# Block attention by pairs of heads, woven into the convolution's units, and a new order of the first transfers

## What was changed

1. `STREAM` is reordered: conv and gnsa now come straight after qkv0, then qmem and memkv. The four conv units of chunk c are woven into pair c of block attention.
2. Block attention takes both heads of a pair at once: scores, turns and values as in `forgetting`, with the banks of `z_tiles`; one branch br after the other. h = 2c + br.
3. The compressed branch takes both heads at once: `kcmp` and `vcmp` are laid out in blocks with zeros between, set by VectorE's memsets.
4. Results: VectorE copies attention's bank 5 to `q_t` (chunk c, whose queries are done), and the convolution writes `mixed`; `gnsa` multiplies `q_t` by its sigmoid and adds to `mixed` (two operations).
5. SP transfers the strips (448 KB each) before the load of unit conv + 4c + 7; GpSimd no longer copies queries. The mem transfer follows conv and attention.
6. The start: SP transfers `hot`, the weights of unit 0, then x; ScalarE's queue takes `rel`, `vec` and the small constants; the large constants follow after four high parts of x. ScalarE makes the high parts of x itself with the gain as scale, and the squares; VectorE makes the low part of unit 0, copies the bias table and adds the squares in PSUM (bank 5). The rows of the bias table are expanded between units 12 and 44.

```diff
 STREAM = [
-    ("qkv0", 20, K8), ("qmem", 8, K8), ("memkv", 16, K8), ("gnsa", 8, K8), ("conv", 32, K8),
+    ("qkv0", 20, K8), ("conv", 32, K8), ("gnsa", 8, K8), ("qmem", 8, K8), ("memkv", 16, K8),
...
@@ sync
+            eng.dma_start(hot[:, :], hot_d).then_inc(sem("rel_in"), 16)
+            load(0)
             for c in range(0, NCH, 2):
                 eng.dma_start(x[:, c:c + 2, :], x_t[:, c:c + 2, :]).then_inc(sem(f"x_in{c // 2}"), 16)
...
+                if conv0 + 7 <= v < conv0 + 32 and (v - conv0) % 4 == 3:
+                    c = (v - conv0 - 7) // 4
+                    eng.wait_ge(sem("n_cadded"), c + 1)
+                    eng.wait_ge(sem("n_biased"), 16 * c + 16)
+                    head_strips(c + 1)
...
@@ tensor, nsa
+                def score(c, br, p, i):
+                    r = slice(64 * p, 64 * p + 64)
+                    return mm(tile(p, 3 - i), q_t[r, c, i * P:(i + 1) * P], kk[r, 2 * br + c // 4, 0:(i + 1) * P],
+                              start=True, stop=True, skip_group_check=True)
...
+                def turn(c, br, p):
+                    h = 2 * c + br
+                    eng.wait_ge(sem("n_scaled"), 8 * h + 4 * p + 4)
...
+                cmp_scores(0)
+                for c in range(NCH):
+                    for br in range(2):
+                        first, second = conv_unit(4 * c + 2 * br), conv_unit(4 * c + 2 * br + 1)
+                        advance(first, 6)
+                        scores(c, br)
+                        if br == 1:
+                            cmp_values(c)
+                        advance(first)
+                        advance(second, 8)
+                        turn(c, br, 0)
+                        advance(second, 8)
+                        turn(c, br, 1)
+                        advance(second)
+                        values(c, br)
+                        if br == 0:
+                            cmp_turn(c)
+                        elif c + 1 < NCH:
+                            cmp_scores(c + 1)
...
@@ scalar, nsa
+                for c in range(NCH):
+                    for br in range(2):
+                        h = 2 * c + br
+                        exps(h, 0)
+                        if br == 0:
+                            cmp_exp(c)
+                        exps(h, 1)
+                        ahead("conv", 0, 2 * h, 4)
+                        if br == 0:
+                            conv_gate(c)
+                        copies(h)
+                        ahead("conv", 0, 2 * h + 1, 4)
+                        if br == 0:
+                            conv_factor(c)
+                            cmp_copy(c)
+                        else:
+                            conv_sigmoid(c)
...
@@ vector, nsa
+                def conv_product(c):
+                    wait("conv_taken_odd", 2 * c + 1)
+                    wait("unit_done", u + 4 * c + 3)
+                    eng.tensor_tensor(cu[:, 2:S + 2], act_t[0][:, :], bank[6][:, :], ALU.mult)\
+                        .then_inc(sem("conv_taken_even"), 1)
...
+                for c in range(NCH):
+                    cmp_bias(c)
+                    if c:
+                        out(c - 1)
+                    bias(2 * c, 0)
+                    cmp_low(c)
+                    bias(2 * c, 1)
+                    scale(2 * c, 0)
+                    scale(2 * c, 1)
+                    cmp_scale(c)
+                    if c:
+                        conv_end(c - 1)
+                    bias(2 * c + 1, 0)
+                    bias(2 * c + 1, 1)
+                    conv_product(c)
+                    scale(2 * c + 1, 0)
+                    scale(2 * c + 1, 1)
+                    if c:
+                        wait("conv_done", c)
+                    conv_taps(c)
...
@@ scalar, ffn(0)
+                    eng.wait_ge(sem("vec_in"), 16)
+                    for k in range(NCH):
+                        if k % 2 == 0:
+                            eng.wait_ge(sem(f"x_in{k // 2}"), 16)
+                        act(a_hi[:, k, :], x[:, k, :], ACT.Copy, scale=vcol("ffn0", k)).then_inc(sem("hi_done"), 1)
+                        if k == 3:
+                            split(1)
+                    eng.dma_start(con[:, 2 * P:], con_d[:, 2 * P:]).then_inc(sem("const_rest"), 16)
+                    for k in range(NCH):
+                        if k >= 2:
+                            eng.wait_ge(sem("x0_added"), k - 1)
+                        act(squares[k % 2][:, :], x[:, k, :], ACT.Square).then_inc(sem("x0_squared"), 1)
                     split(2)
+                    eng.wait_ge(sem("eps_set"), 1)
+                    eng.wait_ge(sem("table_stored"), 16)
...
@@ gpsimd
+            eng.wait_ge(sem("w_lo_ready"), 1)
+            rests(1, 2)
             eng.wait_ge(sem("table_ready"), 2)
             eng.dma_start(table_d[:, :], table[:, :]).then_inc(sem("table_stored"), 16)
+            rests(2, 12)
             eng.wait_ge(sem("table_stored"), 16)
             for h in range(0, NH, 4):
...
                 eng.dma_start(dst, src).then_inc(sem("rows_stored"), 16)
+                rests(12 + 2 * h, 20 + 2 * h)
```

More of the change, by code:

```diff
@@ L353, in build @@
             taken0[nm] = n
-            if nm in tiles or nm in ("gnsa", "conv", "gmem"):
+            if nm in tiles or nm in ("gnsa", "gmem"):
                 n += units
@@ L716, in tiles_by_four @@
                 groups(eng, name, 4, body)
-            def unit_steps(u, dst, hi, lo, parts=None):
-                high, low = w_hi[u % 3], w_lo[u % 5]
-                eng.wait_ge(sem("w_lo_ready"), u + 1)
-                for b in range(K8):
-                    w = slice(b * P, (b + 1) * P)
-                    if parts is not None:
-                        counted, before = parts if isinstance(parts, tuple) else ("lo_done", 2 + parts)
-                        eng.wait_ge(sem(counted), before + b + 1)
-                    mm(dst, high[:, w], hi[:, b], start=b == 0, stop=False)
-                    yield
-                    mm(dst, low[:, w], hi[:, b], start=False, stop=False)
-                    yield
-                    last = mm(dst, high[:, w], lo[:, b], start=False, stop=b == K8 - 1)
-                    if b == K8 - 1:
-                        last.then_inc(sem("unit_done"), 1)
-                    yield
-            def advance(steps, n=3 * K8):
-                for _ in range(n):
-                    next(steps, None)
             def stick_breaking():
@@ L1034, in _ @@
             bias_table()
-            eng.wait_ge(sem("const_in"), 16)
             ffn(0, "ffn0")
@@ L1516, in _ @@
             mem_attention()
-            gate_tiles("gnsa", "tile_taken", taken0["gnsa"])
-            conv()
             eng.wait_ge(sem("tile_taken"), taken0["gmem"])
@@ L1708, in scale @@
-            def scale(pb, i4, n, pre, slot, gate=None):
-                s4 = slice(8 + 4 * slot, 12 + 4 * slot)
-                wait(pre + "exped", i4 + 4 * n + 4)
-                own(eng.reciprocal(stat[:, s4], stat[:, s4]))
-                if gate is not None:
-                    own(eng.tensor_tensor(stat[:, s4], stat[:, s4], gate, ALU.mult))
-                for i in range(4):
-                    v = pb[:, p_at[i]:p_at[i] + (i + 1) * P]
-                    eng.tensor_scalar(v, v, stat[:, 8 + 4 * slot + i:9 + 4 * slot + i], None, ALU.mult)\
-                        .then_inc(sem(pre + "scaled"), 1)
@@ new lines, in conv_taps @@
+                def conv_taps(c):
+                    wait("conv_taken_even", 2 * c + 2)
+                    own(eng.tensor_scalar(cy[:, :], cu[:, 2:S + 2], w(2, c), vcol("convb", c), ALU.mult, ALU.add))
+                    for k in (1, 0):
+                        own(eng.scalar_tensor_tensor(out=cy[:, :], in0=cu[:, k:S + k], scalar=w(k, c), in1=cy[:, :],
+                                                     op0=ALU.mult, op1=ALU.add))
+                    eng.tensor_tensor(cy[:, :], cy[:, :], cb[:, :], ALU.mult).then_inc(sem("conv_gated"), 1)
@@ L1785, in mem_attention @@
+                conv_end(NCH - 1)
+                out(NCH - 1)
             def mem_attention():
@@ L2093, in _ @@
             mem_attention()
-            gnsa()
-            conv()
             gmem()
```

549 lines of the change are left out of this document (262 added, 287 removed).

## The program it belongs to

```
h = rmsnorm(x, mix_norm_g)
q, kv, nsa_g, conv_in, q_mem, merge_g = split(h @ w_in)
o_nsa  = nsa_attention(q, k_cmp, v_cmp, ks, vs, kw, vw, gates, rel_bias)   # 16 heads, 4 groups, head 64
o_conv = gate_b * (conv3(gate_c * x_in) + conv_b)
o_mem  = memory_attention(q_mem, mem, ...)
x = x + (sigmoid(g_nsa) * o_nsa + sigmoid(g_conv) * o_conv + sigmoid(g_mem) * o_mem) @ w_out
```

## Baseline

| what | us |
|---|---|
| median of 3 runs (lowest, highest) | 3076.32 (3074.53, 3080.82) |
| profiled execution, its own time | 3077.45 |
| its span | 3075.6 |
| PE busy (matmul) | 2971.6 |
| DVE, ACT, POOL busy | 1346.0, 1123.0, 1131.1 |
| mean granted PE clock | 0.985 of full |

### Profiler output for the unedited kernel

The page is one execution under the profiler, slowest core; times in us unless marked ns, Lnnn a source line. Parts: engine busy times, 40 slices in busy tenths (PEclk is TensorE's granted clock), DMA queues, the critical chain, the costliest instruction groups (busy, mean ns, idle before and its releaser), DMA issues.

```text
span 3075.6 us, 34289 instructions
## 1 busy us (share of the span) xinstructions
PE 2971.6 (97%) x13506; PEld 2327.8 (76%) x13506; DVE 1346.0 (44%) x2254; ACT 1123.0 (37%) x1853; POOL 1131.1 (37%) x533
## 2 busy tenths in 40 slices
PE   6999989899999999999999999999999999999999
PEld 4888867655576788788888777888888667788887
DVE  5333244266553334643333434533335666533323
ACT  3222233255443222333222545422225465422323
POOL 4444434000043344444444222444443333444443
PEclk9999999699999999999999999999999999999999
DMA  6223222100032222232332111233322233222322
GB/s 236 96 96 108 91 93 90 46 31 31 26 104 68 82 96 96 90 96 98 100 107 86 55 55 42 98 99 98 110 96 88 93 99 107 96 96 96 117 89 82
DMA packets 82351, 275.57 MB, mean 90 GB/s; under 512 B 14191, under 2 KB 20591, under 8 KB 81552
## 3 DMA queue, kind: packets, MB, share of 16 engines
q1 hardware_dynamic: 70944, 249.62, 24.6%
q0 software_dynamic: 10816, 22.64, 2.2%
q10 hardware_dynamic: 432, 1.12, 0.1%
HBM read 271.13 MB, written 10.58 MB: 92 GB/s over the span
## 4 chain that ended last, share of the span: by engine, by line
PE 86%; DVE 7%; ACT 4%; issue 2%; DMA 1%; SPq 0%; POOL 0%; ACTq 0%; DVEq 0%; POOLq 0%
PE bank L428 22%; PE bank L430 22%; PE bank L429 22%; PE bank L726 2%; PE bank L730 2%; PE bank L728 2%; PE bank L594 2%; PE bank L576 2%; PE bank L782 1%; PE bank L586 1%; PE bank L702 1%; DVE tmp L1590 1%; PE bank L751 1%; PE bank L921 1%; PE bank L812 1%
## 5 line engine op out<-in xcount | busy, mean ns | idle before, releaser
L2117 POOL TENSOR_TENSOR w_lo<-raw,w_hi 128x1024 fp32r<-128x1024 f32 (+1 forms) x424 | 1079.4, 2546 | 1576.2 <-ACT w_hi L1077 1576.2
L1077 ACT ACTIVATE w_hi<-raw 128x1024 fp32r<-128x1024 f32 (+1 forms) x424 | 469.4, 1107 | 1401.8 <-PE bank L430 1336.7
L428 PE MATMUL bank<-a_hi,w_hi 128*128 128x512 f32 x2144 | 847.0, 395 | 20.9 <-DVE a_lo L1572 14.3
L430 PE MATMUL bank<-a_lo,w_hi 128*128 128x512 f32 x2144 | 836.9, 390 | 0.0
L429 PE MATMUL bank<-a_hi,w_lo 128*128 128x512 f32 x2144 | 836.9, 390 | 0.0
L428 PEld LDWEIGHTS bank<-a_hi,w_hi 128*128 128x128 f32 x2144 | 404.0, 188 | 118.1 <-issue 21.5
L429 PEld LDWEIGHTS bank<-a_hi,w_lo 128*128 128x128 f32 x2144 | 404.3, 189 | 87.6 <-issue 4.8
L430 PEld LDWEIGHTS bank<-a_lo,w_hi 128*128 128x128 f32 x2144 | 404.0, 188 | 84.3
L428 PE MATMUL bank<-h_hi,w_hi 128*128 128x512 f32 x704 | 273.9, 389 | 0.0
L429 PE MATMUL bank<-h_hi,w_lo 128*128 128x512 f32 x704 | 273.9, 389 | 0.0
L430 PE MATMUL bank<-h_lo,w_hi 128*128 128x512 f32 x704 | 273.9, 389 | 0.0
(11 more groups left out here) (303 smaller groups left out, 3621.8 us busy)
## 6 DMA issues: line engine op xcount, KB each, us to landing
raw<-in_w SPq DMA_DIRECT2D x360, 512.0 KB, 3.4
raw<-in_w SPq DMA_DIRECT2D x64, 704.0 KB, 4.1
bias_rows<-bias_table POOLq DMA_DIRECT2D x4, 2048.0 KB, 30.3
strip<-bias_rows POOLq DMA_DIRECT2D x16, 448.0 KB, 3.5
cw<-in_cw POOLq DMA_DIRECT2D x4, 1024.0 KB, 5.6
terms<-forget_cumsum SPq DMA_DIRECT2D x8, 512.0 KB, 7.3
terms<-forget_cumsum SPq DMA_DIRECT2D x8, 384.0 KB, 6.4
x<-in_x_t SPq DMA_DIRECT2D x4, 512.0 KB, 8.1
```

What stands on the lines that cost most here:

```text
L428: mm(dst, high[:, w], hi[:, kbase + b], start=start and b == 0, stop=False)
L430: last = mm(dst, high[:, w], lo[:, kbase + b], start=False, stop=stop and b == nk - 1)
L1077: act(w_hi[v % 3][:, 0:nk * P], raw[v % 5][:, 0:nk * P], ACT.Copy).then_inc(sem("w_hi_ready"), 1)
L2117: eng.tensor_tensor(w_lo[v % 5][:, 0:nk * P], raw[v % 5][:, 0:nk * P], w_hi[v % 3][:, 0:nk * P].bitcast(F32), ALU.subtract).then_inc(sem(" ...
```

## Measured

Run time went down by 3.2%.

The changed kernel takes **2978.99 us** (median of 4 runs, 2976.51 to 2981.2), the one before 3077.32 beside it: ratio 0.968, interval 0.9665 to 0.9694. That is 98 us less; forecast were 86 less (2991), range 2953 to 3026. The profiled execution took 2977.61 us itself, with a span of 2975.8.

The account below looks back on a forecast made before the run. TensorE bounds the kernel, its matmuls busy for 97% of the span. 3077.45 less 72 us (block attention stage) and 13.7 (start) gave 2991.8, for the median 2991 us; range 2953 to 3026.

Parts of the forecast that it names:

- rival D: Block attention: the two heads' matmuls do not run beside each other, costing 75 us, 3066 in all; chance 0.04.
- The stage: Block attention with convolution woven in: 363 us (bounds 324 and 388) replacing 434.5, a gain of 72 us.
- Work, 40.5 a pair: TensorE's work in one pair: convolution units 21.8 us, two branches 15.3, compressed scores, turn and values, switching 0.3 a branch.
- The first branch's hole, 0.4: First branch of each pair: head 1's scaling, slowed beside GpSimd, ready at 12.4 us, wanted at 12.0.
- The second branch's hole, 3.2: Second branch: product queued before head 0's scaling, which ends 4.8 us after the unit; its turn is wanted at 1.65.
- The clock: Block attention stage: three falls to half clock in eight, 7 us, plus 3 us at the stage's start.
- rival B: Stage: clock falls after nearly every 3.2 us hole, first branch's head 1 late too; stage 388, total 3018; chance 0.23.
- rival C: Stage: clock falls in both branches of each pair without recovering; slower, 65 us a pair if fallen throughout, 3149; chance 0.03.
- The Trainium skill's rule: Scalings: VectorE (two SBUF inputs or two-port mode) and GpSimd hold their shared port per instruction, the other standing still.
- The start: First transfers and units: unit 5 starts at 43.5 us instead of 57.20, gain 13.7 us, bounds 8 and 20.
- The hole of 4 us before the third unit: At the start: PE has a hole of 4 us where unit 2 starts at 28.7.
- ScalarE's table loads and the strips: Stage: 16 Sigmoid-switch loads of 1.28 us and strip transfers moved to SP's queue; nothing on the path, no load later.

Follow-up runs that it names:

- values-apart run: The kernel with the product last, with each value group's four multiplications of head 0 before head 1's four instead of alternating: 2967.14 us, ratio 0.9636.
- the split is late: Changed kernel with ScalarE's first split of a weight unit in each branch placed behind the five copies, product still ahead of the scalings: 2951.88 us, ratio 0.9585.
- the start alone: The kernel before with only the new start, block attention and convolution as before: 3066.62 us against 3078.67, ratio 0.996.
- the product last: Changed kernel with the convolution's product moved behind both scalings in every second branch; pairs start every 39.54 us: 2946.08 us, ratio 0.9565.
- the sigmoid run: Changed kernel with the convolution's sigmoid replaced by a copy, leaving the sigmoid out of the result: 2976.62 us, ratio 0.9666.

## Afterwards

### Why the prediction was right, and where its terms were off

**The mechanism of the gain** stands: the earlier trace rows as the price of a branch for two heads (2.96 and 2.38 us measured), and the values-apart run shows that rival D's doubt had a real object: apart, the value groups alone cost 21 us. The gain was 98 us where 86 were forecast; the stage alone was 13.8 shorter than forecast, since all its terms but one erred to the same side.

**The stage** was forecast at 363 us and took 349.2. Term by term, over eight pairs (from the first compressed scores to the last values there are just eight):
- *Work, 40.5 a pair.* It is 39.54, by the kernel with no hole in it: 7.7 us less in eight. Groups of matmuls were summed by their durations, and those contain the drain of the last one, beside which the next pass already runs: values take 2.38 by their row, but what follows starts 2.31 after them (670.14 to 672.45), turns 1.25 but 1.13 with eight passes of 0.227 taken off (664.18 to 667.13). The compressed values, priced at 1.07, add 0.65: the second branch's scores with them take 3.54 (674.41 to the next pass at 677.95), the first's alone 2.89.
- *The first branch's hole, 0.4.* There is none. The mechanism was right (3.47 us beside GpSimd); scaling of head 1 began 8.24 us after the scores, forecast 8.9, and so it ended 0.2 before the turn: 3.2 us less.
- *The second branch's hole, 3.2.* Its idle time is 2.72, its cost 2.9, which is what my sum meant: 2.4 us less. I had product, reciprocal and gate meet GpSimd at 1.14 us after the unit "whoever wins"; scaling won by 0.12 us (683.44, 683.56), so one of its four instructions ran first. Scaling ended 4.37 after the unit, forecast 4.8.
- *The clock.* Three falls at 2.5 forecast, six at 1.6 came: 9.5 instead of 7. The 3 us at the start of the stage did not come. The price of a fall was too high since I took the 5 us of the earlier trace rows, while here full rate was back after about 3.4 us.
- Sum: -7.7 - 3.2 - 2.4 + 2.5 - 3 = -13.8, as measured (363 to 349.2). That the clock term came out so near is luck: the count was half of what came, the price of one too high by more than half. Of rival B the one part (falls at most holes) is what happened; the other part, head 1 late, and its price are not.

Two passages of the forecast don't hold, though nothing in its sum hangs on them. PE's waits in the kernel before were not all short: besides the 2.6 us that it names there were 10.2 at the very start, 7.5 and 7.2 behind it, and the 18.7 us for ScalarE's copies inside block attention. And rival C's 65 us for a pair at half clock is less than its own rule gives: 40.5 us of work at half rate and 3.6 of holes are 85.

The Trainium skill's rule (SBUF — State Buffer, "Who interferes with whom") carried both holes in the forecast: with it 0.4 and 3.2, without it 0 and 0.8. The runs agree with the rule: 2.72 us of hole with the meeting and, once the split is late, 0.64 without it, where 0.8 was forecast.

**The start** was forecast at 13.7 us; the fifth unit came 14.5 earlier, and the start alone gave 12 (8 to 16). The path was right: the third unit is released by the squares, the split and the low part behind them, and started at 28.72, forecast 28.7; of the clock that I had left open between 42.5 and 44.5 the faster came, 42.73. The hole of 4 us before the third unit was only 0.70, because the first two units lost as much before it: the second hole in the first unit was 3.17 us (low parts at 1.1 us each beside GpSimd's subtraction, which I had, but not that TensorE would stand for it), and the passes behind it ran at half clock. That cost nothing, since the third unit did not wait for them: with the product last the two holes were 2.43 and 1.80, and it started at 28.94.

**ScalarE's table loads and the strips**, costed at nothing, cost nothing: the sigmoid run tells no difference, and within the stage PE waits for no transfer and no weight (its waits there are the 21.8 us, and 0.7 for ScalarE's copy of `vcmp` at the beginning).

### What to carry to other kernels

When two heads' small matmuls use different halves of TensorE, alternate them instruction by instruction; one head after the other gave back 21 us here. When a hole is made of a wait in a queue and of a slow instruction behind it, look what else runs at that moment. Here moving either the waiting product or the other engine's subtraction gave back 27 to 33 us, with no work removed. A distance put between two steps is worth what it hides, so take it out once to learn what that is; here it hid a slowing by GpSimd's subtraction, and moving that made it needless.

### What the runs showed that I had not expected

- Holes of 1.6 us, sixteen in a stage of some 340 us, never brought TensorE's clock down; holes of 2.72 us did in six cases of eight, in the same weave. What the two spared pairs had in common with each other the traces do not tell.
- A fall lasted about 3.4 us and cost 1.6, about half of that.
- Idle time shows a wait as too cheap. By the pairs' lengths a hole of 2.72 us cost 2.9, since the row of the pass before it runs on for 0.16 us after the next could have started.
- Taking a wait of 2.4 us out of the start gave 5.3 us, since the split behind it, and the meeting of the low parts with GpSimd, went out of the same chain.
